# Sums of weight blocks for a seven-product down projection: VectorE on whole bfloat16 blocks in place of GpSimd on float32 pieces

**Profile.** The page is one execution under the profiler, slowest core; times in us unless marked ns, Lnnn a source line. Parts: engine busy times, 40 slices in busy tenths (PEclk is TensorE's granted clock), DMA queues, the critical chain, the costliest instruction groups (busy, mean ns, idle before and its releaser), DMA issues.

```text
span 2642.3 us, 40782 instructions; the slowest of 8 cores (2624.1 to 2642.3 us)
## 1 busy us (share of the span) xinstructions
PE 2390.6 (90%) x11566; PEld 1106.7 (42%) x11788; DVE 2086.7 (79%) x3399; ACT 1150.1 (44%) x1764; POOL 1682.5 (64%) x1240
## 2 busy tenths in 40 slices
PE   8899956996696696999999999999999999999998
PEld 3345422442242242444444444444444444444454
DVE  6886781691792798898989898988989897989813
ACT  3462530460360361535446372636354554627270
POOL 5672457348548576776949495867668594948560
PEclk9999978998798798999999999999999999999999
DMA  9798576785385385776767667777667676766653
GB/s 176 187 177 207 163 188 184 211 259 156 108 256 172 108 252 178 224 250 217 243 219 235 246 215 255 225 252 225 239 220 246 228 233 235 220 247 218 242 167 106
DMA packets 101644, 554.06 MB, mean 210 GB/s; under 512 B 12945, under 2 KB 23441, under 8 KB 46129
## 3 DMA queue, kind: packets, MB, share of 16 engines
q1 hardware_dynamic: 70882, 449.63, 49.6%
q0 software_dynamic: 30544, 101.82, 18.5%
HBM read 532.32 MB, written 64.21 MB: 226 GB/s over the span
## 4 chain that ended last, share of the span: by engine, by line
PE 64%; DMA 10%; POOL 8%; issue 8%; DVE 7%; ACT 1%; DVEq 0%; POOLq 0%; ACTq 0%
PE bank L472 25%; PE bank L533 12%; PE bank L341 11%; PE bank L435 7%; DMA sb_mix<-wblk 6%; PE bank L490 5%; DMA wscr<-sb_mix 3%; DVE bank L1092 1%; DMA sb_wring<-wblk 1%; PE bank L572 1%; DVE sb_rb L1323 1%; DVE sb_rb L1327 1%; PE bank L450 1%; POOL sb_ptmp L1639 1%; DVE sb_csum L1186 1%
## 5 line engine op out<-in xcount | busy, mean ns | idle before, releaser
L1092 DVE SCALAR_TENSOR_TENSOR bank<-sb_vext,sb_params,bank 128x512 f32<-128x512 f32 x1740 | 1152.6, 748 | 0.0
L472 PE MATMUL bank<-sb_hT,sb_wring 128*128 128x512 bf16 x3818 | 845.3, 380 | 37.1 <-DMA sb_wring<-wblk 32.4
L472 PEld LDWEIGHTS bank<-sb_hT,sb_wring 128*128 128x128 bf16 x3904 | 382.7, 98 | 495.6 <-issue 39.7
L533 PE MATMUL bank<-sb_wring,sb_rb 128*128 128x512 bf16 x2072 | 465.7, 383 | 4.6 <-POOL sb_rb L1719 2.0
L895 ACT ACTIVATE sb_rtmp<-bank 128x512 f32<-128x512 f32 (+1 forms) x525 | 307.3, 585 | 243.3 <-PE bank L472 238.2
L905 ACT ACTIVATE sb_rb<-sb_rtmp 128x512 bf16<-128x512 f32 (+1 forms) x524 | 325.0, 620 | 48.5 <-ACT sb_rtmp L895 0.8
L341 PE MATMUL bank<-sb_xT,sb_wring 128*128 128x512 bf16 x1408 | 321.6, 382 | 1.7
L490 PE MATMUL bank<-sb_wring,sb_rb 128*128 128x512 bf16 x1096 | 258.5, 396 | 69.8 <-DVE sb_xrt L1299 38.8
L533 PEld LDWEIGHTS bank<-sb_wring,sb_rb 128*128 128x128 bf16 x2112 | 208.2, 99 | 257.8 <-issue 16.5
L785 ACT ACTIVATE sb_tmp<-sb_acc 128x512 f32<-128x512 f32 x64 | 38.2, 622 | 557.4 <-DVE sb_acc L1101 556.9
L1299 DVE TENSOR_TENSOR sb_xrt<-bank,sb_xrt 128x512 f32<-128x512 f32 x40 | 27.6, 690 | 279.4 <-PE bank L490 154.5
(11 more groups left out here) (196 smaller groups left out, 2808.3 us busy)
## 6 DMA issues: line engine op xcount, KB each, us to landing
sb_wring<-wscr SPq DMA_DIRECT2D x371, 1024.0 KB, 6.1
sb_xrt<-xp SPq DMA_DIRECT2D x64, 512.0 KB, 12.9
yp<-sb_xrt POOLq DMA_DIRECT2D x60, 512.0 KB, 4.5
sb_wring<-wblk POOLq DMA_DIRECT2D x21, 1024.0 KB, 13.2
wscr<-sb_wring SPq DMA_DIRECT2D x18, 1024.0 KB, 10.8
sb_xT<-xpt POOLq DMA_DIRECT2D x15, 1024.0 KB, 15.2
sb_acc<-wblk POOLq DMA_DIRECT2D x16, 512.0 KB, 7.8
sb_mix<-wblk POOLq DMA_DIRECT2D x16, 512.0 KB, 8.8
```

The source lines that it names most:

```text
L472: mm = pe.e.matmul(out, w[:, k, i * 128:(i + 1) * 128], HT(t)[:, k, 0:T], start=k == 0, stop=k == 7)
L533: mm = pe.e.matmul(o[:], a, w[:, k, :], start=frees is not None and q + k == 0, stop=q == 1 and k == 7, skip_group_check=frees is None)
L1092: dve.e.scalar_tensor_tensor(out=o[:], in0=src, scalar=wk, in1=o[:], op0=ALU.mult, op1=ALU.add).then_inc(s_tap.h, s_tap.tick((t, c, k)))
```

**Old kernel.**

| | before |
|---|---|
| measured, median of 3 (lowest, highest) | 2650.66 us (2642.04, 2929.02) |
| profiled execution, its own time | 2643.63 us |
| its span on the slowest core (core 4) | 2642.3 us |
| spans of all cores | 2624.1 to 2642.3 us |
| TensorE matmul busy, share | 2390.6 us, 90% |
| VectorE busy, share | 2086.7 us, 79% |
| GpSimd busy, share | 1682.5 us, 64% |
| ScalarE busy, share | 1150.1 us, 44% |
| mean granted TensorE clock of the cores | 0.956 to 0.960 |

**Reference program.**

```python
z = x @ w_in + b_in                          # 1024 -> 1536: pool input u, value a, gate g
v = a * sigmoid(g)
A = (windowed_mean(u) - u) @ w_pool * scale  # 4 groups, windows 2, 4, 8, 16
B = silu(layer_norm(depthwise_conv31(v)))    # 512 channels, 31 taps
h = layer_norm(ALPHA * x + concat(A, B) @ w_out + b_out)
y = layer_norm(ALPHA * h + relu(h @ w_up) ** 2 @ w_down)   # 1024 -> 4096 -> 1024
```

**Patch.** The pieces on GpSimd go. VectorE makes the sums, in tile 1 for the even blocks and in tile 2 for the odd ones, as two halves of 128x2048 of each block; SyncE's queue loads the four source blocks from the bfloat16 scratch into buffers that are free at that time (the temporaries of the convolution's norm, the upper parts of `acc` and `mix`) and stores the sums back. Seven products are used from tile 2 on instead of tile 4. `pe_stats` moves from behind the fifth product to the middle of the sixth; in VectorE's program the two row statistics of the first columns (`dve_bn2(i, 0, r)`) move from ahead of the convolution's end to the end of the tile. ScalarE's squares of the next tile's first two convolution chunks move behind the last up block in tiles 1 and 2.

```diff
-W0 = 4
-PIECES = {1: range(0, 5), 2: range(5, 10), 3: range(10, 15), 4: range(15, 16)}
+W0 = 2
+WSUM = {1: 0, 2: 1}
...
+                if p == 5 and q == 0:
+                    pe_stats(t + 1)
-        def pe_down_seven(t, nx):
+        def pe_down_seven(t):
             for p in range(7):
                 pe_product(t, p)
-                if p == 4:
-                    pe_stats(nx)
...
-                    if mc == 26:
+                    if mc == (31 if i in WSUM else 26):
                         act_prep(nx, 0)
                         act_prep(nx, 1)
...
+        def dve_wsum_a(t):
+            for n in range(2):
+                sl = slice(n * 2048, n * 2048 + 2048)
+                dve.wait_ge(s_tl[f"R{n}"], t)
+                dve.wait_ge(s_tl["M"], (t, 0))
+                dve.e.tensor_tensor(out=wsM[:, sl], in0=wsR[n], in1=wsM[:, sl], op=ALU.subtract).then_inc(s_tc.h, s_tc.tick((t, 1, n)))
+            for n in range(2):
...
+                dve.wait_ge(s_tl["L"], t)
+                dve.e.tensor_tensor(out=wsR[n], in0=wsL[:, sl], in1=wsR[n], op=ALU.subtract).then_inc(s_tc.h, s_tc.tick((t, 3, n)))
+            for n in range(2):
...
+                dve.e.tensor_tensor(out=wsL[:, sl], in0=wsL[:, sl], in1=wsM[:, sl], op=ALU.subtract).then_inc(s_tc.h, s_tc.tick((t, 2, n)))
+        def dve_wsum_b(t):
+            for n in range(2):
...
+                dve.wait_ge(s_tl["M"], (t, 1))
+                dve.e.tensor_tensor(out=wsM[:, sl], in0=wsM[:, sl], in1=wsL[:, sl], op=ALU.subtract).then_inc(s_tc.h, s_tc.tick((t, 4, n)))
...
-                step(taps, 94)
+                if i in WSUM:
+                    step(taps, 20)
+                    dve_wsum_a(i)
+                    step(taps, 22)
+                    dve_wsum_b(i)
+                    step(taps, 52)
+                else:
+                    step(taps, 94)
                 if wino(i):
                     step(taps, 5)
                     for r in range(2):
                         dve_first_cols(i, r)
-                        dve_bn2(i, 0, r)
...
                     dve_conv_ln(nx)
-                    for r in range(2):
-                        dve_shared(i, r)
+                    dve_shared(i, 0)
+                    dve_bn2(i, 0, 0)
+                    dve_shared(i, 1)
+                    dve_bn2(i, 0, 1)
...
-        def pool_piece_in(t, n):
...
-        def pool_piece(n):
...
+        def sp_wsum_in(t):
+            q = WSUM[t]
+            sp.wait_ge(s_wo, (t, 1, 3))
+            sp.wait_ge(s_mixc, (t, 3))
+            sp_scratch_done(17 + q)
+            for n in range(2):
+                sp.e.dma_start(out=wsR[n], in_=wscr[17 + q][:, n * 2048:n * 2048 + 2048]).then_inc(s_tl[f"R{n}"].h, s_tl[f"R{n}"].tick(t))
+            sp_scratch_done(19 + q)
+            sp.e.dma_start(out=wsL, in_=wscr[19 + q]).then_inc(s_tl["L"].h, s_tl["L"].tick(t))
+            sp_scratch_done(13 + q)
+            sp.wait_ge(s_v, (t + 1, 3))
+            sp.e.dma_start(out=wsM, in_=wscr[13 + q]).then_inc(s_tl["M"].h, s_tl["M"].tick((t, 0)))
+        def sp_wsum_out(t):
+            q = WSUM[t]
+            sp.wait_ge(s_tc, (t, 1, 1))
+            sp.e.dma_start(out=wscr[21 + q], in_=wsM).then_inc(s_ts["M"].h, s_ts["M"].tick((t, 0)))
+            for n in range(2):
+                sp.wait_ge(s_tc, (t, 3, n))
+                sp.e.dma_start(out=wscr[25 + q][:, n * 2048:n * 2048 + 2048], in_=wsR[n]).then_inc(s_ts[f"R{n}"].h, s_ts[f"R{n}"].tick(t))
+        def sp_wsum_in2(t):
+            q = WSUM[t]
+            sp.wait_ge(s_tc, (t, 2, 1))
+            sp.wait_ge(s_ts["M"], (t, 0))
+            sp_scratch_done(15 + q)
+            sp.e.dma_start(out=wsM, in_=wscr[15 + q]).then_inc(s_tl["M"].h, s_tl["M"].tick((t, 1)))
+            sp.e.dma_start(out=wscr[27 + q], in_=wsL).then_inc(s_ts["L"].h, s_ts["L"].tick(t))
+        def sp_wsum_out2(t):
+            q = WSUM[t]
+            sp.wait_ge(s_tc, (t, 4, 1))
+            sp.e.dma_start(out=wscr[23 + q], in_=wsM).then_inc(s_ts["M"].h, s_ts["M"].tick((t, 1)))
...
-                    if nx and 4 <= k < 8:
+                    if i in WSUM and 4 <= k < 11:
+                        if k == 4:
+                            sp_wsum_in(i)
+                        elif k == 7:
+                            sp_wsum_out(i)
+                        elif k == 8:
+                            sp_wsum_in2(i)
+                        elif k == 10:
+                            sp_wsum_out2(i)
+                        else:
+                            sp_x(nx, {5: 0, 6: 1, 9: 2}[k])
+                            if k == 9:
+                                sp_x(nx, 3)
+                    elif nx and 4 <= k < 8:
                         sp_x(nx, k - 4)
```

More of the change, by code:

```diff
@@ L180, in emit @@
         rb = sb("rb", [128, 32, TT], BF16)
[L181 to L185, removed]
+        tmpb = sb("tmp", [128, 4, TT])
+        tmps = [tmpb[:, i, :] for i in range(4)]
+        lnb = sb("lnb", [128, 4 * TT])
+        lnq, lnA, csum = lnb[:, 0:TT], lnb[:, TT:2 * TT], lnb[:, 2 * TT:3 * TT]
+        cbuf, qbuf = (lnb[:, 3 * TT:4 * TT].bitcast(BF16)[:, i * TT:(i + 1) * TT] for i in range(2))
         rtmp = [sb(f"rtmp{i}", [128, TT]) for i in range(2)]
@@ L208, in emit @@
               acc[:].rearrange("p a n -> p (a n)").bitcast(BF16)[:, 2048:4096].rearrange("p (a n) -> p a n", a=8)]
-        stage = [acc[:, 2, :], acc[:, 3, :], mixf[:, 1024:1536], mixf[:, 1536:2048]]
+        wsR = [a.rearrange("p a n -> p (a n)") for a in s3][::-1]
+        wsM = tmpb[:].rearrange("p a n -> p (a n)").bitcast(BF16)
+        wsL = lnb[:].bitcast(BF16)
         hTf = hT[:].rearrange("p a n -> p (a n)").bitcast(F32)
@@ L213, in emit @@
         rowsrc = xrt[0:1, 3:8, :]
-        onerow = lnq[0:1, 0:128]
+        onerow = lnb[0:1, 0:128]
         xrb = xrt[:].rearrange("p a n -> p (a n)").bitcast(BF16)
@@ L247, in emit @@
         s_dg, s_pa = ev("diag"), ev("tap_sum")
-        s_tl = [ev(f"w_sums_in{k}", 16) for k in range(2)]
-        s_ts = [ev(f"w_sums_out{k}", 16) for k in range(2)]
+        s_tl = {k: ev("w_sums_in_" + k, 16) for k in ("R0", "R1", "M", "L")}
+        s_ts = {k: ev("w_sums_out_" + k, 16) for k in ("R0", "R1", "M", "L")}
         s_tc = ev("w_sums")
@@ L667, in pe_program @@
                 if wino(i):
-                    pe_down_seven(i, nx)
+                    pe_down_seven(i)
                     continue
@@ L779, in act_prep @@
             if c == 0:
+                if not smp(t) and t - 1 in WSUM:
+                    act.wait_ge(s_ts["M"], (t - 1, 1))
                 act.wait_ge(s_v, tmp_of[n_glu[0] - 1])
@@ L796, in act_prod @@
             wk = params[:, P_CW + 3 * KC + k:P_CW + 3 * KC + k + 1]
-            act.e.activation(out=o[:], in_=v0[:, 3, k:k + TT], func=AF.Identity, bias=pcol(P_CB, 3) if n == 0 else 0.0,
+            act.e.activation(out=o, in_=v0[:, 3, k:k + TT], func=AF.Identity, bias=pcol(P_CB, 3) if n == 0 else 0.0,
                              scale=wk).then_inc(s_pr.h, s_pr.tick(n))
@@ L849, in act_silu @@
                 act.wait_ge(s_dn, (t - 1, "w", 7, 1))
-            if not smp(t) and t - 1 in PIECES:
-                act.wait_ge(s_ts[1], PIECES[t - 1][-1])
+            if not smp(t) and t - 1 in WSUM:
+                act.wait_ge(s_ts["R1"], t - 1)
             act.wait_ge(s_a2, (t, c))
@@ L1098, in dve_taps @@
                                 dve.wait_ge(s_dn, (t - 1, "w", 7, 1))
-                            if c > 1 and t - 1 in PIECES:
-                                dve.wait_ge(s_ts[0], PIECES[t - 1][-1])
+                            if c > 1 and t - 1 in WSUM:
+                                dve.wait_ge(s_ts["R0"], t - 1)
                             dve.e.scalar_tensor_tensor(out=acc[:, c, :], in0=src, scalar=wk, in1=o[:], op0=ALU.mult,
@@ L1179, in dve_sum_step @@
             dve.wait_ge(*conv_of(t, c))
+            if not smp(t) and t - 1 in WSUM:
+                dve.wait_ge(s_ts["L"], t - 1)
             if c == 1:
@@ L1300, in dve_y1 @@
                                 op=ALU.add).then_inc(s_y1.h, s_y1.tick((t, h, c)))
+        def dve_wsum_a(t):
[5 more added lines that the diff above has]
+            for n in range(2):
+                sl = slice(n * 2048, n * 2048 + 2048)
+                dve.wait_ge(s_tl["L"], t)
+                dve.wait_ge(s_tc, (t, 1, n))
+                dve.e.tensor_tensor(out=wsR[n], in0=wsL[:, sl], in1=wsR[n], op=ALU.subtract).then_inc(s_tc.h, s_tc.tick((t, 3, n)))
+            for n in range(2):
+                sl = slice(n * 2048, n * 2048 + 2048)
+                dve.wait_ge(s_tc, (t, 3, n))
+                dve.e.tensor_tensor(out=wsL[:, sl], in0=wsL[:, sl], in1=wsM[:, sl], op=ALU.subtract).then_inc(s_tc.h, s_tc.tick((t, 2, n)))
+        def dve_wsum_b(t):
+            for n in range(2):
+                sl = slice(n * 2048, n * 2048 + 2048)
+                dve.wait_ge(s_tl["M"], (t, 1))
+                dve.wait_ge(s_tc, (t, 2, n))
```

(22 more changed lines are left out.)

**Effect.** The kernel now needs 4.7% less time.

The changed kernel takes 2521.89 us (median of four, 2515.8 to 2850.94) against 2646.35 us for the kernel before (four runs): a ratio of 0.953, 95% interval 0.949 to 0.957. It is 124 us faster, where 196 had been forecast. Some executions are disturbed on one or both halves of the chip (2850.94 and 2929.02 us are of such), and no ratio in this document counts them.

A forecast was written before the change was run, and what follows sets the result against it. TensorE was taken to bound the kernel from the sixth tile on, with GpSimd's pieces delaying earlier tiles. Savings of 108, 25, 44 and 21 us made 198, giving 2452 us; 2455 was forecast, range 2425 to 2490.

The forecast's parts named there:

- The main cause of the gain: Tiles 1 to 3: old pieces keep GpSimd waiting for transfers, delaying weight casts and residual rows; TensorE waits 22.20 and 28.50 us.
- the 198 us saved in the sum: Whole kernel: 108 saved in tiles 2 and 3, 25 in tile 4, 44 in tile 1, 21 by later statistics.
- Later statistics: 21 saved: Ten late tiles: of 2.79 us a tile without matmuls, about 2.1 go, 21 us saved in all.
- 292 us instead of 400.2: Tiles 2 and 3: 141 us each with seven products and no pieces, about 10 more for VectorE's sums; 108 us saved.
- expected at 151: Tile 2: 141 us with seven products and no pieces, plus about 10 us for VectorE's sums.
- the 10 us allowed for them: Tile 2: about 10 us more for VectorE's eight sums, since VectorE has no room in that tile.
- at most 14 had been said: Tiles 1 and 2: VectorE's eight sums of 128x2048 in each take at most 14 us, likely 10 to 14.
- Tile 3, expected at 141: Tile 3: 141 us with seven products and no pieces, without VectorE's sums.
- 178 us: Tile 1: matmuls need 158.61 us, seven blocks are still cast from float32; 178 instead of 222.2 us, 44 saved.
- 25 us saved: Tile 4, the fifth tile: 25 us saved of its 166.2 us.
- The way that was named as the strongest to a bad end: Early tiles: SyncE's waits for sums precede reloads, ring runs dry, most of 177 us eaten, 2610 us; slower overall 0.01.
- Only one tile of sums had been expected to be near VectorE's limit: Tiles 1 and 2: VectorE has room for the sums in tile 1 but not in tile 2.

**Why the prediction was right in direction and wrong in size.**

The prediction was 2455 us with a range of 2425 to 2490, and the kernel took 2521.89 us.

**The main cause of the gain was named rightly.** It said that GpSimd, stopped by the transfers of the old pieces, held up the casts of weights in tile 1 and the residual rows in tiles 2 and 3, and that TensorE's waits there would go. They did: tiles 1 to 4 fell from 786 to 651 us, and of the four largest kinds of waits of TensorE in them, 173 us in all, 13 us is left; waits for reloads from the scratch, 37 us, are the largest that came instead. That it is not the two added tiles with seven products was shown by a kernel with seven products from tile 4 on as before and the rest of the change kept: it took 2525.33 us, the same as the changed kernel within the measurement. With both changes of the statistics undone the ratio was 0.945, so they aren't the gain either. The change also moved two of ScalarE's squares in tiles 1 and 2, and no kernel undid that alone; but in tiles 1 to 4 of the kernel before, none of TensorE's waits was ended by ScalarE. A kernel with the old code and only the pieces taken out was not run either. That the pieces are the cause is shown by exclusion, by the waits, and by the chain that ended last: from 500 to 900 us of the kernel before, a third of it (34%) is loads and stores of the pieces.

The steps that missed, by their share of the 76 us between the 198 us saved in the sum and the 121.5 us between the profiled spans (another 3 us of it lie ahead of tile 1, and 1 us behind tile 14):

- **"Later statistics: 21 saved" was the largest error, 30 us.** The step was that the two statistics matmuls, put half a product later on TensorE, no longer wait for VectorE, and that about 2.1 us in each of ten tiles is saved. Tiles 5 to 14 became 9 us longer on the slowest cores. TensorE no longer waits 2 us a tile for VectorE's sums, but VectorE's norm of the convolution can only begin behind the statistics matmuls. They now stand half a product, 3.45 us, later, and VectorE's program is in order: it comes to the out projection 5.7 us behind its first matmul instead of 2.0 us, and the transposes of the next tile wait 2.9 us. With the matmuls back in their old place, tiles 5 to 14 took 1424.56 instead of 1438.51 us. So this part of the change loses 14 us. The step took a wait that goes for time that is saved, though VectorE was the engine on which both places depend.

  More than half of VectorE's 3.7 us of further delay is a collision that the new place brings about. The second of two operations on `sb_vext` now starts 0.05 us behind an operation of GpSimd, at 1374.46 us, and takes 2.85 us; with the matmuls early it takes 0.69. Over tiles 5 to 14 these 40 operations take 49.0 us instead of 28.0. Here are the rows of the changed kernel, then that of the kernel with the matmuls early. That the collision makes up so much is read from the rows; no run removed it alone.

```profile
1373.85 3.46 DVE L1075 SCALAR_TENSOR_TENSOR sb_vext<-sb_tmp 128x512 f32<-128x512 f32 x2
...
1374.41 2.36 POOL L1736 TENSOR_TENSOR sb_xrt<-sb_xrt,sb_row 128x1024 f32<-128x1024 f32 x1 [0.90 <-ACT sb_xrt L931]
```

```profile
1368.38 1.35 DVE L1075 SCALAR_TENSOR_TENSOR sb_vext<-sb_tmp 128x512 f32<-128x512 f32 x2
```

- **Tiles 2 and 3, "292 us instead of 400.2": they took 313.4, 21 us missed.** Nearly all of it is tile 2, expected at 151 and measured at 168.2 us. Without sums it takes 140.4 us, with VectorE's operations alone 153.3: the 10 us allowed for them were about right (13), though VectorE was busy with them for 17.4 us in the changed kernel, where at most 14 had been said (11.6 us in tile 1). What was not in the sum were the transfers and the waits for them, another 15 us. Tile 3, expected at 141, took 145.2 us.
- **Tile 1, "178 us": it took 191.1, 16 us missed by the stretches used in the prediction (44 saved, 28 measured).** The prediction looked at the matmuls' 158.61 us and at the casts and gave the sums' transfers no price. They move 8.56 MB, and at the 225 GB/s at which this tile runs that is 38 us, an estimate. Without the sums tile 1 took 154.8 us, and with VectorE's operations but not their transfers 154.5. The tile moved 40.8 MB in 222 us before and 43 MB after, so that 178 us needs 241 GB/s. With the sums of tile 1 made later, one core reached that, and its tile 1 took 177.0 us.
- **Tile 4, "25 us saved": 19.** This is a size again: 141 us had been taken for a tile with later statistics, and it is 146.7.

The way that was named as the strongest to a bad end, that SyncE's queue waits for VectorE's sums ahead of the weight reloads, is real but small. Here is the queue in tile 1 of the changed kernel, followed by what VectorE waited for:

```profile
360.39 0.32 SPq L1932 DMA_DIRECT2D wscr<-sb_mix  x1
360.86 0.96 SPq L1907 DMA_DIRECT2D sb_wring<-wscr  x1
382.78 0.32 SPq L1939 DMA_DIRECT2D sb_tmp<-wscr  x1
...
385.72 0.33 SPq L1907 DMA_DIRECT2D sb_wring<-wscr  x1
```

```profile
353.30 1.23 DVE L1315 TENSOR_TENSOR sb_tmp<-sb_acc,sb_tmp 128x2048 bf16<-128x2048 bf16 x1 [14.25 <-DMA sb_tmp<-wscr]
...
402.11 2.36 DVE L1331 TENSOR_TENSOR sb_tmp<-sb_tmp,sb_lnb 128x2048 bf16<-128x2048 bf16 x2 [25.02 <-DMA sb_tmp<-wscr]
```

The reload at 360.86 us goes out only behind the stores of sums that VectorE could not make before 353.30 us, and the queue then stands until 382.78 us, when the store of the first sums has landed and its buffer can be loaded again. Putting these waits two to three reloads later shortened tile 1 by 8 us over the cores (14 on core 3), with 23.7 us of idle TensorE left on that core. The rest is put down to the bytes, which is argued from the rates and not shown alone. Only one tile of sums had been expected to be near VectorE's limit, and that was right: with VectorE's operations and no transfers of sums, tile 1 took 154.5 us (next to no cost) and tile 2 153.3 us (13 us).

**What to carry to other kernels.**

An engine that waits for transfers inside an in-order program makes all its other work late, and taking such a detour out can be worth far more than its busy time: GpSimd's busy time fell by 68 us in all, TensorE's idle time by 118. Before a wait is counted as a saving, follow what the awaited engine does next: if both the old and the new place depend on the same full engine, moving the wait can cost as much as it gives, or more (14 us here). Look also at what the delayed operations then run beside. And work that is moved to another engine brings its transfers along: price them at the rate at which the stage already runs, in MB over GB/s, beside the operations themselves.

**What the runs showed of the hardware.**

The same subtraction of 128x2048 in bfloat16 took VectorE from 1.21 to 3.38 us. The long ones coincide with long operations of GpSimd. VectorE and GpSimd in tile 2 of the changed kernel:

```profile
539.25 3.38 DVE L1320 TENSOR_TENSOR sb_acc<-sb_lnb,sb_acc 128x2048 bf16<-128x2048 bf16 x1
542.55 1.21 DVE L1320 TENSOR_TENSOR sb_mix<-sb_lnb,sb_mix 128x2048 bf16<-128x2048 bf16 x1
```

```profile
538.39 3.16 POOL L1730 TENSOR_TENSOR sb_xrt<-sb_xrt,sb_row 128x1024 f32<-128x1024 f32 x1
541.53 4.28 POOL L1723 TENSOR_SCALAR sb_xrt<-sb_xrt,sb_stat 128x1024 f32<-128x1024 f32 x1
...
551.58 1.20 POOL L1723 TENSOR_SCALAR sb_xrt<-sb_xrt,sb_stat 128x1024 f32<-128x1024 f32 x1
```

VectorE's sum of 3.38 us ends at 542.6 us, about 1.1 us behind the end of GpSimd's operation, as if its 1.2 us of work stood behind a wait for it. GpSimd's operation at 541.53 us takes 4.28 us beside VectorE's next sums, against 1.20 us for the same operation beside VectorE's convolution operations, which take one of their inputs from a bank. In the steady tiles VectorE's 128x512 operation on `sb_vext`, with both inputs in SBUF, took 2.85 us beside GpSimd and 0.69 us otherwise. The Trainium skill, "SBUF — State Buffer", section "Who interferes with whom", has a rule for this: a VectorE instruction with two inputs in SBUF contends with a GpSimd instruction that reads SBUF, the shared ports are an exclusive lock, and the order of issue decides who blocks. This trace agrees, with 3.38 against 1.21 us for VectorE behind GpSimd and 4.28 against 1.20 us for GpSimd. The Trainium skill, "VectorE: DVE Perf Modes", section "The perf-mode tier table", gives 1224 ns for a bfloat16 `tensor_tensor` of 2048 elements; the 1.21 us of the undisturbed sums agree.

Where TensorE idled, its clock was also lower: in the changed kernel's tile 1 the granted clock was 0.89 and the matmuls took 155.38 us, without the sums 0.99 and 149.27 us for the same work. A short wait did not always cost clock: of the ten waits of 2.64 to 3.20 us for the transposes in tiles 5 to 14 of the changed kernel, six had a stretch at 0.50 (1.2 GHz) that began within 1.4 us of their end, as from 960.6 to 964.0 us, and four had none.
